# Other PSUM banks for the last expert's down products in a two-layer hybrid block, and gathering in pairs

### What does this kernel compute?

```python
cap = EC_CAPACITY * T // N_EXPERTS            # 64 of the 512 latent tokens, 32 of the 256 context tokens
aff = jax.nn.softmax((h @ w_router).astype(jnp.float32), axis=-1)
top_w, top_idx = lax.top_k(aff.transpose(0, 2, 1), cap)
xg = jax.vmap(lambda hb, ib: hb[ib])(h, top_idx)
hid = jax.nn.silu(jnp.einsum('becd,edf->becf', xg, w_gate)) * jnp.einsum('becd,edf->becf', xg, w_up)
ye = jnp.einsum('becf,efd->becd', hid, w_down) * top_w[..., None].astype(h.dtype)
return jax.vmap(lambda ib, yb: jnp.zeros((T, D), h.dtype).at[ib.reshape(-1)].add(yb.reshape(-1, D)))(top_idx, ye)
```

### Which lines change?

In the last expert of each turn (j = 3) the down products go to banks 4, 5 and 2 instead of 6, 7 and 3, and no longer wait for the third expert's results to be taken. Where the next turn first writes bank 2 (its third product group) and banks 4 and 5 (its first transposes), TensorE waits for those results instead. VectorE takes the results of the third bank first instead of last, for all experts; the first of the two counts follows the third operation. Gathering for turns 1 to 3 rotates through two banks instead of three, and goes two pieces ahead of each of the four steps of `down` instead of 3, 2, 2 and 1.

```diff
--- before.py
+++ after.py
@@ -581,6 +581,13 @@
 
             mine = [d for d in range(KD) if (d in XG_DVE) == (dt in XG_DVE)]
             return (xg_odd_ok if dt in XG_DVE else xg_sum_ok), g * len(mine) + (mine.index(dt) + 1)
+
+        def down_banks(j):
+
+            return [ps[n] for n in ((6, 7, 3) if j < GE - 1 else (4, 5, 2))]
+
+        def gather_banks(g):
+            return 2 if g else 3
 
         def slot_bank(g, p):
             return 5 if g else 5 + p
@@ -1355,7 +1362,7 @@
 
             def experts_in_groups(l):
                 nq = 2 * NQ[l]
-                GATHER_AT = ((0, 1, 2), (3, 4), (5, 6), (7,))
+                GATHER_AT = ((0, 1), (2, 3), (4, 5), (6, 7))
 
                 def gate_up(g, j, first, final):
 
@@ -1367,6 +1374,8 @@
                         for kk in range(2):
                             k = 2 * kp + kk
                             for r, w in enumerate((gate[:, kk, 0:512], up[:, kk, 0:512], gate[:, kk, 512:1024])):
+                                if g and (j, k, r) == (0, 0, 2):
+                                    pe.wait_ge(ye_ok, before("ye_ok", l) + g * 8 - 1)
                                 for b in range(3):
                                     mm(ps[r][32 * b:32 * b + 32, :], c_xg[:, k, j, 32 * b:32 * b + 32], w, start=k == 0, stop=k == KD - 1)
                                 last = mm(ps[r][96:128, :], c_xg[:, k, j, 32 * r:32 * r + 32], up[:, kk, 512:1024],
@@ -1386,8 +1395,9 @@
                     for dt in GATHER_AT[0] if gathers else ():
                         gather(g + 1, dt)
                     pe.wait_ge(hidT_act, before("hidT_act", l) + g * 8 + (2 * j + 2))
-                    if j:
+                    if 0 < j < GE - 1:
                         pe.wait_ge(ye_ok, before("ye_ok", l) + g * 8 + 2 * j)
+                    first_half, second_half, rest = down_banks(j)
                     for kp in range(4):
                         i = PAIR_LOADS.index((j, "down", kp))
                         for dt in GATHER_AT[kp] if gathers and kp else ():
@@ -1398,17 +1408,19 @@
                             w, flags = raw_pair(l, g, i)[:, kk, :], dict(start=k == 0, stop=k == KD - 1)
                             rows = [c_hidT[:, k, 32 * b:32 * b + 32] for b in range(3)]
                             for b in range(3):
-                                mm(ps[6][32 * b:32 * b + 32, :], rows[b], w[:, 0:512], **flags)
-                            mm(ps[7][96:128, 0:256], rows[0], w[:, 768:1024], **flags)
-                            mm(ps[6][96:128, 0:256], rows[1], w[:, 768:1024], **flags)
+                                mm(first_half[32 * b:32 * b + 32, :], rows[b], w[:, 0:512], **flags)
+                            mm(second_half[96:128, 0:256], rows[0], w[:, 768:1024], **flags)
+                            mm(first_half[96:128, 0:256], rows[1], w[:, 768:1024], **flags)
                             for b in range(3):
-                                mm(ps[7][32 * b:32 * b + 32, 0:256], rows[b], w[:, 512:768], **flags)
-                            last = mm(ps[3][96:128, 0:256], rows[2], w[:, 768:1024], **flags)
+                                mm(second_half[32 * b:32 * b + 32, 0:256], rows[b], w[:, 512:768], **flags)
+                            last = mm(rest[96:128, 0:256], rows[2], w[:, 768:1024], **flags)
                         last.then_inc(p_used, 1)
 
                 def hidden_turned(g, j):
 
                     pe.wait_ge(hid_ok, before("hid_ok", l) + g * 8 + (2 * j + 2))
+                    if g and j == 0:
+                        pe.wait_ge(ye_ok, before("ye_ok", l) + g * 8)
                     for b, rows in enumerate((c_act[0:ROWS, 0, :], g_hid[0:ROWS, :])):
                         for k in range(4):
                             last = tr(ps[4 + b][:, k * ROWS:(k + 1) * ROWS], rows[:, tile(k)], ident[0:ROWS, 0:ROWS])
@@ -1429,10 +1441,10 @@
 
                     if dt == 0:
                         pe.wait_ge(rows_in, 48 * g + 48)
-                    if dt >= 3:
-                        pe.wait_ge(*scaled_by(g, dt - 3))
+                    if dt >= gather_banks(g):
+                        pe.wait_ge(*scaled_by(g, dt - gather_banks(g)))
                     for p in range(3):
-                        last = tr(ps[dt % 3][:, tile(p)], g_rows[p][:, tile(dt)], ident)
+                        last = tr(ps[dt % gather_banks(g)][:, tile(p)], g_rows[p][:, tile(dt)], ident)
                     last.then_inc(xg_up, 1)
 
                 def selection_turned(g, first):
@@ -1785,7 +1797,7 @@
                     act.wait_ge(xg_up, before("xg_up", l) + g * KD + (dt + 1))
                     for s in range(2):
                         c, n = ((0, CAPL), (CAPL, CAPC))[s]
-                        last = do(c_xg[:, dt, :, c:c + n], ps[dt % 3][:, GE * c:GE * (c + n)].rearrange("p (a b) -> p a b", a=GE),
+                        last = do(c_xg[:, dt, :, c:c + n], ps[dt % gather_banks(g)][:, GE * c:GE * (c + n)].rearrange("p (a b) -> p a b", a=GE),
                                   ACT.Identity, scale=scl[:, 1, dt, s:s + 1], bias=modT[l][:, 24 + dt, s:s + 1])
                     last.then_inc(xg_sum_ok, 1)
 
@@ -2305,13 +2317,14 @@
                 def results(g, j):
                     dve.wait_ge(p_used, before("p_used", l) + g * PER_TURN + pair_used("down", j))
                     r, lat, ctx_rows = 64 * (j % 2), ye_l[:, j // 2, :], ye_c[32 * j:32 * j + 32, :]
-                    v.tensor_tensor(lat[r:r + 64, 0:512], ps[6][0:64, :], gate5[0:64, 0:512], ALU.mult)
-                    v.tensor_tensor(ctx_rows[:, 0:512], ps[6][64:96, :], gate5[64:96, 0:512], ALU.mult).then_inc(ye_ok, 1)
-                    v.tensor_tensor(lat[r:r + 64, 512:768], ps[7][0:64, 0:256], gate5[0:64, 512:768], ALU.mult)
-                    v.tensor_tensor(ctx_rows[:, 512:768], ps[7][64:96, 0:256], gate5[64:96, 512:768], ALU.mult)
-                    v.tensor_tensor(lat[r:r + 32, 768:1024], ps[7][96:128, 0:256], gate5[96:128, 768:1024], ALU.mult)
-                    v.tensor_tensor(lat[r + 32:r + 64, 768:1024], ps[6][96:128, 0:256], gate5[96:128, 768:1024], ALU.mult)
-                    v.tensor_tensor(ctx_rows[:, 768:1024], ps[3][96:128, 0:256], gate5[96:128, 512:768], ALU.mult).then_inc(ye_ok, 1)
+                    first_half, second_half, rest = down_banks(j)
+                    v.tensor_tensor(ctx_rows[:, 768:1024], rest[96:128, 0:256], gate5[96:128, 512:768], ALU.mult)
+                    v.tensor_tensor(lat[r:r + 64, 0:512], first_half[0:64, :], gate5[0:64, 0:512], ALU.mult)
+                    v.tensor_tensor(ctx_rows[:, 0:512], first_half[64:96, :], gate5[64:96, 0:512], ALU.mult).then_inc(ye_ok, 1)
+                    v.tensor_tensor(lat[r:r + 64, 512:768], second_half[0:64, 0:256], gate5[0:64, 512:768], ALU.mult)
+                    v.tensor_tensor(ctx_rows[:, 512:768], second_half[64:96, 0:256], gate5[64:96, 512:768], ALU.mult)
+                    v.tensor_tensor(lat[r:r + 32, 768:1024], second_half[96:128, 0:256], gate5[96:128, 768:1024], ALU.mult)
+                    v.tensor_tensor(lat[r + 32:r + 64, 768:1024], first_half[96:128, 0:256], gate5[96:128, 768:1024], ALU.mult).then_inc(ye_ok, 1)
 
                 def one_hot(g, first):
                     if not first:
@@ -2336,7 +2349,7 @@
                     dve.wait_ge(xg_up, g * KD + (dt + 1))
                     for s in range(2):
                         c, n = ((0, CAPL), (CAPL, CAPC))[s]
-                        last = v.tensor_scalar(c_xg[:, dt, :, c:c + n], ps[dt % 3][:, GE * c:GE * (c + n)].rearrange("p (a b) -> p a b", a=GE),
+                        last = v.tensor_scalar(c_xg[:, dt, :, c:c + n], ps[dt % gather_banks(g)][:, GE * c:GE * (c + n)].rearrange("p (a b) -> p a b", a=GE),
                                                scl[:, 1, dt, s:s + 1], modT[l][:, 24 + dt, s:s + 1], ALU.mult, ALU.add)
                     last.then_inc(xg_odd_ok, 1)
```

### What did one profiled run look like?

How to read it: one execution, slowest core, us unless ns; L and a number is a source line. 1 busy time by engine, 2 the same in 40 slices (tenths; PEclk the granted TensorE clock), 3 DMA queues, 4 the chain that set the end, 5 groups by cost and what they waited for, 6 DMA issues and landing times. The chain is left out here.

```text
span 2692.7 us, 40790 instructions
## 1 busy us (share of the span) xinstructions
PE 2458.0 (91%) x17440; PEld 1562.6 (58%) x17440; DVE 1060.2 (39%) x2329; ACT 674.8 (25%) x1322; POOL 87.6 (3%) x145
## 2 busy tenths in 40 slices
PE   5999999999898599999999789999899869999998
PEld 3888877777676234444444479886677633333432
DVE  4536354344773413213232465446358431111113
ACT  3621232221532112111121253134236220010101
POOL 1000100000000000000100000000000000000000
PEclk9999999999998799999999999999999979999999
DMA  6111565255631689897989312132216279999996
GB/s 212 56 48 33 166 198 171 86 169 181 225 122 46 255 335 379 311 387 295 377 333 348 141 40 64 49 109 75 67 59 192 83 284 405 409 409 409 409 409 279
DMA packets 241827, 580.71 MB, mean 216 GB/s; under 512 B 11462, under 2 KB 120240, under 8 KB 240624
## 3 DMA queue, kind: packets, MB, share of 16 engines
q1 hardware_dynamic: 232160, 550.21, 55.2%
q0 software_dynamic: 9488, 27.90, 3.2%
HBM read 554.94 MB, written 23.13 MB: 215 GB/s over the span
## 5 line engine op out<-in xcount | busy, mean ns | idle before, releaser
L964 PE MATMUL ps<-h_hi,m_lo 128*128 128x512 f32 (+1 forms) x1152 | 345.7, 371 | 1.7 <-DVE arena L2114 1.7
L1371 PE MATMUL ps<-arena 128*32 128x512 f32 x1740 | 258.8, 593 | 1.1 <-ACT arena L1788 1.1
L1372 PE MATMUL ps<-arena 128*32 128x512 f32 x588 | 257.6, 593 | 0.0
L937 PE MATMUL ps<-m_lo,h_hi 128*128 128x256 f32 (+1 forms) x1248 | 235.4, 291 | 9.2 <-DVE m_lo L2087 7.0
L964 PEld LDWEIGHTS ps<-h_hi,m_lo 128*128 128x128 f32 x1152 | 208.1, 190 | 53.9 <-issue 17.1
L937 PEld LDWEIGHTS ps<-m_lo,h_hi 128*128 128x128 f32 x1248 | 198.0, 196 | 17.7 <-issue 13.7
L964 PE MATMUL ps<-h_lo,m_lo 128*128 128x512 f32 (+1 forms) x576 | 205.2, 356 | 0.0
L1510 PE MATMUL ps<-arena 128*64 128x512 f32 x832 | 187.8, 597 | 11.2 <-DMA arena<-in_moe_w_up 8.6
L937 PE MATMUL ps<-m_lo,h_lo 128*128 128x256 f32 (+1 forms) x624 | 178.2, 286 | 0.0
L1371 PEld LDWEIGHTS ps<-arena 128*32 128x32 f32 x1740 | 70.5, 110 | 162.5 <-issue 161.4
L937 PE MATMUL ps<-h_hi,m_lo 128*128 128x512 f32 (+1 forms) x512 | 142.6, 356 | 11.4 <-DVE h_lo L2192 10.5
(11 more groups left out here) (396 smaller groups left out, 4407.2 us busy)
## 6 DMA issues: line engine op xcount, KB each, us to landing
arena<-in_moe_w_up SPq DMA_DIRECT2D x101, 1024.0 KB, 12.9
arena<-in_moe_w_gate SPq DMA_DIRECT2D x100, 1024.0 KB, 11.8
arena<-in_moe_w_down SPq DMA_DIRECT2D x100, 1024.0 KB, 13.2
ring<-in_w_in SPq DMA_DIRECT2D x42, 1024.0 KB, 5.4
arena<-in_ada_w SPq DMA_DIRECT2D x40, 1024.0 KB, 5.6
oT<-in_moe_w_up SPq DMA_DIRECT2D x27, 1024.0 KB, 14.9
oT<-in_moe_w_down SPq DMA_DIRECT2D x24, 1024.0 KB, 9.0
oT<-in_moe_w_gate SPq DMA_DIRECT2D x16, 1024.0 KB, 8.4
```

Source lines behind the costliest of these rows:

```text
L937: last = mm(to, stationary, moving, start=at == 0 and k == 0, stop=at == 2 and k == KD - 1)
L964: last = mm(to, w[:, k, cols], h[:, k, seg], start=n == 0 and k == 0, stop=n == 2 and k == KD - 1)
L1371: mm(ps[r][32 * b:32 * b + 32, :], c_xg[:, k, j, 32 * b:32 * b + 32], w, start=k == 0, stop=k == KD - 1)
L1372: last = mm(ps[r][96:128, :], c_xg[:, k, j, 32 * r:32 * r + 32], up[:, kk, 512:1024], start=k == 0, stop=k == KD - 1)
```

### How long did it take before?

| | |
|---|---|
| time, median of 3 runs | 2693.24 us (2690.92 to 2693.59) |
| the profiled execution, its time and its span | 2694.54 us, 2692.7 us |
| granted TensorE clock, mean | 0.969 of full speed |
| TensorE busy, whole span | 2458.0 us (91%) |
| TensorE busy, 1050 to 1200 us and 1200 to 1360 us | 146.36 of 150 us and 154.45 of 160 us, clock 1.00 |
| share of the DMA engines in the same stretches | 0.90 and 0.92 |

### What did the forecast say?

The prediction took layer 0's experts to be bound by TensorE where the change acts. Added 3.9 us less removed 7.2 us gave -3.3 us, so 2690.0 us, 0.12% less, with 2686.5 to 2693.5 us expected.

### Faster or slower?

The kernel needs nearly the same time, 0.31% less.

| | before | after |
|---|---|---|
| median of 8 runs each | 2690.84 us (2687.76 to 2693.59) | 2683.79 us (2677.40 to 2685.76) |
| profiled execution: time, span | 2694.54, 2692.7 us | 2682.95, 2681.1 us |
| granted clock, mean | 0.969 | 0.970 |

The ratio is 0.9969, 95% interval 0.9959 to 0.9978: faster by 0.31%, 8.3 us of 2690.84 (5.9 to 11.0); the two medians lie 7.05 us apart. The prediction had 2690.0 us and no difference.

The account below looks back on a forecast made before the run.

Parts of the forecast that it names:

- the new wait: Next turn's third product group, sharing a bank with the last down products, waits for VectorE: 1.3 us in three turns, 3.9 us.
- The wait is VectorE's hold on the three banks: Ahead of the last expert's down products: four waits, 8.7 us in all, held up by three banks VectorE is still taking.
- the copies of the hidden rows set the new start: First turn's last down: ScalarE's copies end at 1056.20, so products can start at about 1056.4, 2.1 us earlier.
- The third piece of gathering: No longer fills the gap ahead of the last down; moves between the products and costs some 0.4 us there.
- the prediction's 7.2 us of gain less that piece: Wait removed ahead of the last down, net of moved gathering: 3 x 1.7 + 2.1 = 7.2 us.
- Gathering through two banks waits for nothing: Two-bank gathering at the steps of down: no wait expected, since a step of products lies between its pairs.
- the predicted signal at 1073.5: Second turn's start: VectorE counts the first results at about 1073.5, where the third product group began at 1072.22 before.
- the bound of 0.2%: Whole-kernel threshold for a difference; chances: faster by over 0.2% 0.24, within 0.2% 0.71, slower 0.05.
- the new wait overlaps more than counted: Rival at the third product group: up to 7 us gained, 2686 us; no own chance, faster by over 0.2% had 0.24.
- the earlier products would meet weights that had not arrived: Rival at the last down: 7.2 us return as DMA waits, 3.9 us remain, 2697 us; no own chance, slower had 0.05.

### Why was the prediction wrong: the gain was sized right, the new wait three times too long?

The main cause of the measured outcome is one wait of TensorE, four times in layer 0. Before, the last expert's down products of a turn had to accumulate in the banks from which VectorE was still taking the third expert's results, and started 3.8 us after the last transposes; with banks of their own they start after 1.57 to 1.85 us. That wins 8.6 us. Of these 1.0 us goes to a piece of gathering that had been hidden in the wait and 1.35 us to a new wait at the next turn, and 6.3 us stay in the traces (450.88 us before and 444.53 after, for the stretch from the first turn's last transposes to the start of the last turn's last down). With that wait alone put back into the changed kernel it took 2694.31 us, 0.15% more than before (0.06 to 0.24%) instead of 0.31% less.

The steps, one by one:

- *The wait is VectorE's hold on the three banks, and the copies of the hidden rows set the new start.* Right. The prediction had the products 2.1 us earlier in each of four turns; the two traces show 2.23, 1.94, 2.23 and 2.23. In the first turn they now start at 1054.23, 0.06 us behind the copies' end at 1054.17. The Trainium skill (Perfetto Trace Analysis, Optimization Strategy) says that the same gap repeating on the engine that should be saturated can mean too little SBUF or PSUM for the next tile. The trace agrees: four gaps, 8.7 us in all, on an engine that is busy for 146.36 of 150 us around them, and another set of banks took them down to 1.0 us.
- *The third piece of gathering, which had been hidden in that wait, costs 0.4 us in three turns.* Right, a little high: 0.32 us. So the prediction's 7.2 us of gain less that piece stood against 8.6 - 1.0 = 7.6 measured.
- *Gathering through two banks waits for nothing.* Right with two pieces ahead of every step of down; with the old order of 3, 2, 2 and 1 pieces in two banks a piece waited 0.84 us for ScalarE, and the time was 2684.65 us.
- *The next turn's third product group, which now shares bank 2 with the last down products, waits 1.3 us for VectorE in each of three turns, 3.9 us.* This is the step that failed: it cost 0.45 us, 1.35 in all. VectorE's signal was timed well, the start of the waiting group was not. The prediction counted the rows of gate and up products as one product group each, 0.43 us, and so had the third group begin 0.86 us after the first. But the page of before lists the line of these products, L1371, with 1740 + 564 = 2304 instructions, where the loops make 16 experts x 8 k x 3 groups x 3 = 1152 products: each float32 product stands in the trace as two matmul instructions, and a group fills two rows, 0.86 us. The third group thus began 1.72 us after the first, at 1073.08, 0.4 us ahead of the predicted signal at 1073.5 and not 1.3. These are the two lines of the page, and TensorE's first, third and fifth row of the second turn before:

```profile
L1371 PE MATMUL ps<-arena 128*32 128x512 f32 x1740 | 258.8, 593 | 1.1 <-ACT arena L1788 1.1
...
L1371 PE MATMUL ps<-oT,arena 128*32 128x512 f32 x564 | 89.4, 606 | 0.0
```

```profile
1071.36 0.60 PE L1371 MATMUL ps<-arena 128*32 128x512 f32 x3
...
1072.22 0.60 PE L1371 MATMUL ps<-arena 128*32 128x512 f32 x3
...
1073.08 0.61 PE L1371 MATMUL ps<-arena 128*32 128x512 f32 x3
```

With a count of its own, which came 1.4 us earlier, the wait was gone from the trace and the stretch was 1.2 us shorter: that is all it was worth. The Trainium skill (FP8 and Floating Point Precision, TensorE Precision Notes) says that true FP32 takes four passes through the array; what this trace shows is two instructions for each product, and no run here shows how many passes one of them makes.

With that one term at its size the same sum reads 1.35 - 7.2 = -5.9 us, 0.22%, on the other side of the bound of 0.2%. The prediction had named this way out, that the new wait overlaps more than counted and up to 7 us are gained; the other, that the earlier products would meet weights that had not arrived, did not come: the trace has no wait for a DMA there. Of the 6.2 us between the forecast of 2690.0 and the measured 2683.79, 2.6 us are this term (3.9 - 1.35), 0.4 us the net gain (7.6 against 7.2), and 2.4 us the starting point: the forecast was counted from 2693.24 us, the median of three runs, and eight runs gave 2690.84. The other 0.8 us, and the 2 us between the 6.3 us that the traces account for and the 8.3 us of the ratio, lie within the interval of 5.9 to 11.0 us. A part of them may be the clock: behind three of the twelve waits ahead of the last down, in three traces, TensorE's granted clock fell to half for some 3.4 us, at a price of 1.7 us each time, and in three traces without the wait it never did. That would be 1.7 us in an execution, an estimate from three traces; no experiment here shows it.

The profile after, laid beside the first trace of before, would have claimed too much: the stretch of the change is 9.2 us shorter there. 2.9 us of it were two pauses of TensorE (1.2 us) and one stretch at half clock (1.7 us) which that execution of the kernel before had; a second trace of the same kernel had neither.

### What carries over to other kernels?

When a wait sits between two groups that use the same banks, price three things: the wait itself, the work that had been hiding in it, and the wait that the borrowed bank gets at its next user. For the last one, count products against instructions before taking a row of the timeline for a step of the program. And when a gain of a few microseconds is read off two traces, split the stretch into steps that occur in every turn: a step that should not have changed but did may belong to one execution, and a second trace of the kernel before tells whether it comes again. Look for it in the traces of the experiments too: here the lower clock stood in two of the three traces that have the wait, and in none of the three without it.

### What did the runs show of the hardware that was not expected?

- In one execution of the kernel before, TensorE paused amid the second expert's down products in three turns, 5.3 to 5.5 us behind their start, 0.6 to 0.8 us each, with no wait in the program there. In the first turn it went on at 1016.98, and SyncE issued its next load at 1017.00, 5.52 us behind the start of these products, where in the second trace it did so after 2.85 us. Neither the second trace of the same kernel nor those of the changed kernels have such a pause (10.49 to 10.50 us for the same products in all of them). What stopped the two engines is open.
- A wait of TensorE can be followed by a loss larger than a term of this sum. Behind three of the twelve waits ahead of the last down (1.93, 2.26 and 2.92 us of idle time, in the first trace of before and the one with the wait put back) the granted clock fell from 1.00 to 0.50, that is from 2.4 to 1.2 GHz, for some 3.4 us of busy time, and the down products took 1.7 us longer (14.54 us instead of 12.88). Behind the other nine, of 1.9 to 2.9 us too, it stayed at 1.00, and so it did at the twelve places in the three traces without the wait. What decides between the two is open.
- The run time goes with the granted clock by more than this change's smaller terms: the kernel after took 2677.40 us in a run with a mean clock of 0.971 and 2685.76 us in one with 0.967. At one and the same mean clock, 0.968, seven runs of the kernel before took 2690.29 to 2692.51 us and two of the kernel after 2684.63 and 2684.82: some 6 us apart, as the traces have it.
